# Heads, sample sums and convolution placed at other quarters of an attention stage

**Profile.** One profiled execution on the slowest core, in us unless ns is written; L12 is line 12 of the kernel. 1 busy time (PEld: TensorE's weight loads), 2 busy tenths in 40 slices (PEclk: granted clock), 3 DMA queues, 4 the chain that ended last, 5 costly groups with the idle time before them and its releaser, 6 DMA issues.

```text
span 2690.7 us, 47199 instructions
## 1 busy us (share of the span) xinstructions
PE 2601.6 (97%) x18858; PEld 2498.1 (93%) x18858; DVE 1480.6 (55%) x2052; ACT 906.3 (34%) x969; POOL 324.2 (12%) x541
## 2 busy tenths in 40 slices
PE   8999999999999999999887899999999999999998
PEld 7999999999999998886664799999999999999997
DVE  5555555555555544467777345555555555555654
ACT  5232323222232342344344433232322222222443
POOL 3000000000000120235764010000000000000222
PEclk9999999999999999999898899999999999999999
DMA  6444444444444459989998744444444444444342
GB/s 241 149 155 144 154 142 154 145 152 153 143 155 141 145 186 348 334 301 367 381 373 313 285 147 157 143 155 142 154 148 149 149 147 156 142 154 142 139 157 86
DMA packets 93543, 506.24 MB, mean 188 GB/s; under 512 B 10561, under 2 KB 10562, under 8 KB 53890
## 3 DMA queue, kind: packets, MB, share of 16 engines
q1 hardware_dynamic: 92306, 496.59, 52.3%
q0 software_dynamic: 1136, 8.32, 0.9%
HBM read 495.63 MB, written 9.23 MB: 188 GB/s over the span
## 4 chain that ended last, share of the span: by engine, by line
PE 89%; DMA 3%; ACT 2%; SPq 2%; issue 1%; POOL 1%; DVE 1%; POOLq 0%; DVEq 0%; ACTq 0%
PE bank L1670 26%; PE bank L1671 25%; PE bank L1672 25%; PE bank L1755 3%; PE bank L1756 3%; PE bank L1757 3%; PE bank L1805 2%; PE bank L1844 2%; POOL ssq L569 1%; DMA raw<-k_pool 1%; DMA raw<-v_pool 1%; DMA raw<-slabs_out 1%; SPq L476 1%; SPq L481 1%; PE bank L1830 0%
## 5 line engine op out<-in xcount | busy, mean ns | idle before, releaser
L1670 PE MATMUL bank<-x_hi,w_hi 128*128 128x320 f32 x3456 | 1071.5, 310 | 19.1 <-DVE x_lo L1116 10.1
L1671 PE MATMUL bank<-x_lo,w_hi 128*128 128x320 f32 x3456 | 1069.3, 309 | 0.0
L1672 PE MATMUL bank<-x_hi,w_lo 128*128 128x320 f32 x3456 | 1069.2, 309 | 0.0
L1099 DVE TENSOR_TENSOR w_lo<-raw,w_hi 128x2048 fp32r<-128x2048 f32 x301 | 689.4, 2290 | 298.0 <-ACT w_hi L697 278.7
L697 ACT CAST w_hi<-raw 128x2048 fp32r<-128x2048 f32 x286 | 544.3, 1903 | 794.6 <-PE bank L1672 794.5
L1670 PEld LDWEIGHTS bank<-x_hi,w_hi 128*128 128x128 f32 x3456 | 649.9, 188 | 22.4 <-issue 13.1
L1671 PEld LDWEIGHTS bank<-x_lo,w_hi 128*128 128x128 f32 x3456 | 650.1, 188 | 0.2
L1672 PEld LDWEIGHTS bank<-x_hi,w_lo 128*128 128x128 f32 x3456 | 650.0, 188 | 0.0
L1670 PE MATMUL bank<-mid_hi,w_hi 128*128 128x320 f32 x1408 | 435.3, 309 | 1.0 <-DVE w_lo L1099 1.0
L1672 PE MATMUL bank<-mid_hi,w_lo 128*128 128x320 f32 x1408 | 435.1, 309 | 0.0
L1671 PE MATMUL bank<-mid_lo,w_hi 128*128 128x320 f32 x1408 | 435.1, 309 | 0.0
(11 more groups left out here) (219 smaller groups left out, 1936.3 us busy)
## 6 DMA issues: line engine op xcount, KB each, us to landing
raw<-slabs_ffn SPq DMA_DIRECT2D x263, 1024.0 KB, 4.8
raw<-k_pool SPq DMA_DIRECT2D x128, 512.0 KB, 6.7
raw<-v_pool SPq DMA_DIRECT2D x128, 512.0 KB, 6.3
raw<-slabs_in SPq DMA_DIRECT2D x64, 512.0 KB, 7.0
raw<-slabs_ple SPq DMA_DIRECT2D x18, 1024.0 KB, 4.8
raw<-slabs_out SPq DMA_DIRECT2D x16, 1024.0 KB, 6.1
raw<-slabs_in SPq DMA_DIRECT2D x8, 1024.0 KB, 4.8
h<-x_t SPq DMA_DIRECT2D x4, 640.0 KB, 9.2
```

The costliest lines, as they stand in the source:

```text
L1099: vt.tensor_tensor(w_lo[n % 2][:, :, :], raw[n % 4][:, :].rearrange("p (k n) -> p k n", n=P), w_hi[n % 2][:, :, :].bitcast(F32), ALU.subtr ...
L1670: mm(out, w_hi[w2][:, t, :], xh, start=start, stop=False)
L1671: mm(out, w_hi[w2][:, t, :], xl, start=False, stop=False)
L1672: return mm(out, w_lo[w2][:, t, :], xh, start=False, stop=stop)
```

**Starting point.**

| what | us |
|---|---|
| median of three runs (range) | 2693.4 (2690.52 to 2694.3) |
| profiled execution, its time | 2692.69 |
| profiled execution, its span | 2690.7 |
| TensorE busy in the span | 2601.6 (97%) |
| VectorE busy | 1480.6 (55%) |
| ScalarE busy | 906.3 (34%) |
| GpSimd busy | 324.2 (12%) |

**Computes.**

```python
h = h + 0.5 * swiglu(rms_norm(h, W['g_ffn1']), ...)
u = rms_norm(h, W['g_mix']) @ W['w_in']        # q | k | v | conv value and gate
w = softmax(s1) - lam * softmax(s2)            # differential attention, 8 heads
o_attn = rms_norm(w @ v, g_subln) * 0.8        # prompt heads; samples use the paged cache
u = a * sigmoid(g)                             # conv, 1024 channels
y = depthwise_conv(concat([conv_prev, u]), w_dw, 31 taps) + b_dw
o_conv = silu(group_layer_norm(y, g_cn, b_cn)) # 8 groups of 128 channels
h = h + concat(o_attn, o_conv) @ W['w_out']
h = h + 0.5 * swiglu(rms_norm(h, W['g_ffn2']), ...)
```

**Modification.** Heads are no longer tied to the convolution's period: a head begins at the fixed quarters of `HEAD_AT` (scores), is turned one quarter later, weighed with values two later, scaled three later. The convolution's first quarter is 10 instead of 8, the value slabs move to other quarters, and GpSimd sums its sample taps in buffers of its own (`y_s`) instead of in the columns of `y_c`. The last copies into the output projection's input are regrouped.

```diff
-FIRST_CONV = GROUPS * LAG
+FIRST_VALUES = GROUPS * LAG
+FIRST_CONV = FIRST_VALUES + 2
...
-V_AT = {8: (0,), 9: (1,), 10: (2, 3), 11: (4,), 12: (5,), 13: (6, 7)}
+HEAD_AT = (11, 13, 16, 18, 21, 23, 26, 28)
+V_AT = {8: (0,), 9: (1, 2), 10: (3,), 11: (4,), 12: (5, 6), 13: (7,)}
...
             def sample_taps(c):
                 pool.wait_ge(u_done, c + 1)
+                if c >= 2:
+                    pool.wait_ge(s_rest, RESTED[c - 1])
                 if c:
-                    pool.wait_ge(ln_d, c)
-                ys = y_c[:, SEQ:NTOK].rearrange("p (s t) -> p s t", t=TS)
+                    pool.wait_ge(s_tapped, TAPPED[c])
+                ys = y_s[c % 2][:, :, :]
...
-                vt.tensor_tensor(ys, ys, y_rest[:, :, :], ALU.add).then_inc(s_rest, 1)
+                vt.tensor_tensor(ys, y_s[c % 2][:, :, :], y_rest[:, :, :], ALU.add).then_inc(s_rest, 1)
...
 (ScalarE, in the loop over quarters)
-                if r == 2:
-                    if 0 <= hd < HEADS:
-                        head_out(hd)
+                if turned_head is not None:
+                    head_exps(turned_head)
+                if ended_head is not None:
+                    head_out(ended_head)
...
-                if t == 32:
+                if t == 33:
                     conv_upper(0, 4, "conv_a")
-                if t == 33:
-                    heads_upper(0, 7, "heads_a")
-                if t == 35:
-                    conv_upper(4, 7, "conv_b")
+                if t == 34:
+                    heads_upper(0, HEADS, "heads_a")
             b = NB - 1
...
-            heads_upper(7, 8, "heads_b")
+            conv_upper(4, 7, "conv_b")
...
 (VectorE, in the loop over quarters)
+                if head_at(t - 3) is not None:
+                    head_scale(head_at(t - 3))
...
+                if r == 0 and 0 <= c - 1 < 8:
+                    taps(c - 1, 8, 13)
+                if r == 1 and 0 <= c - 1 < 8:
+                    taps(c - 1, 17, 21)
+                if r == 2 and 0 <= c - 1 < 7:
+                    sample_added(c - 1)
+                    conv_center(c - 1)
+                if turned_head is not None:
+                    head_weights(turned_head)
...
+                if begun_head is not None:
+                    head_read(begun_head)
...
-                if t == 32:
+                if t == 34:
                     conv_lower(0, 4, "conv_a")
-                if t == 33:
-                    heads_lower(0, 7, "heads_a")
                 if t == 35:
-                    conv_lower(4, 7, "conv_b")
+                    heads_lower(0, HEADS, "heads_a")
             b = NB - 1
+            conv_swish(6)
             sample_added(7)
             conv_center(7)
             out_store(b - 1)
-            heads_lower(7, 8, "heads_b")
             conv_scale(7)
+            conv_lower(4, 7, "conv_b")
...
 (TensorE, in the loop over quarters)
+                if ended_head is not None:
+                    head_values(ended_head)
                 if slabs:
                     any_half(slabs[0], 0)
+                    if ended_head is not None:
+                        head_sum(ended_head)
...
                 weigh(b, q)
+                if ended_head is not None and not slabs:
+                    head_sum(ended_head)
+                if begun_head is not None:
+                    head_scores(begun_head)
+                if turned_head is not None:
+                    head_turn(turned_head)
```

More of the change, by code:

```diff
@@ L99, in conv_step, with head_at @@
     return divmod(t - FIRST_CONV, PERIOD)
-V_AT = {8: (0,), 9: (1,), 10: (2, 3), 11: (4,), 12: (5,), 13: (6, 7)}
+HEAD_AT = (11, 13, 16, 18, 21, 23, 26, 28)
+def head_at(t):
+    return HEAD_AT.index(t) if t in HEAD_AT else None
+V_AT = {8: (0,), 9: (1, 2), 10: (3,), 11: (4,), 12: (5, 6), 13: (7,)}
 def slabs_at(t):
@@ L109, in slabs_at @@
     c, r = conv_step(t)
-    conv = (16 + 2 * c + r,) if c < 8 and r < 2 else ()
+    conv = (16 + 2 * c + r,) if 0 <= c < 8 and r < 2 else ()
     return conv + tuple(8 + j for j in V_AT.get(t, ()))
@@ L119, in splits_at @@
 def splits_at(t):
[L121 to L130, removed]
+    return slabs_at(t)[1:] + slabs_at(t + 1)[:1] if t >= 8 else slabs_at(t + 1)[:1]
 def ring_order():
@@ L249, in hymba_step @@
         y_rest = place("y_rest", [P, NB, TS])
+        y_s0 = place("y_s0", [P, NB, TS])
         x2_hi = place("x2_hi", [P, KD, NTOK], F32R, offset=qk_at)
@@ L280, in hymba_step @@
         v_buf = in_mid("v_buf", [P, NTOK])
+        y_s = [y_s0, in_mid("y_s1", [P, NB, TS])]
         in_et = region(et_at, et_at + 4 * 8 * P)
@@ L431, in hymba_step @@
         S_PARTS = ((SEQ, NTOK - TS), (NTOK - TS, NTOK))
-        XO = {"conv_a": 1, "heads_a": 2, "conv_b": 3, "heads_b": 4, "conv_c": 5, "sample_a": 6, "sample_b": 7}
+        XO = {"conv_a": 1, "heads_a": 2, "conv_b": 3, "conv_c": 4, "sample_a": 5, "sample_b": 6}
         FIRST_USE = {HEADS + 4: "conv_b", KD - 1: "conv_c", 0: "sample_b"}
@@ L936, in _ @@
             half_up(1)
-            for t in range(FIRST_CONV):
+            for t in range(FIRST_VALUES):
                 for k in splits_at(t):
@@ L941, in _ @@
             exp_scores(0, (0, 1, 4, 2, 3))
-            for t in range(FIRST_CONV, QUARTERS - GROUPS):
+            for t in range(FIRST_VALUES, QUARTERS - GROUPS):
                 it, q = divmod(t, GROUPS)
@@ L945, in _ @@
                 c, r = conv_step(t)
-                hd = c - 1
+                begun_head, turned_head, ended_head = head_at(t), head_at(t - 1), head_at(t - 2)
                 first = [2 * PROC_AT[k] + e for k in splits_at(t)[:1] for e in range(2)]
@@ L950, in _ @@
                     out_read(b - 1)
-                if r == 0 and 0 <= hd - 1 < HEADS:
-                    head_root(hd - 1)
                 if first:
@@ L957, in _ @@
                     v_copy(V_AT[t - 1][-1])
-                if t == FIRST_CONV + 7:
+                if t == FIRST_VALUES + 7:
                     out_read(0)
+                if turned_head is not None:
+                    head_exps(turned_head)
+                if ended_head is not None:
+                    head_out(ended_head)
                 exp_scores(it - 1, ((0,), (1, 4), (2,), (3,))[q])
-                if r == 2:
-                    if 0 <= hd < HEADS:
-                        head_out(hd)
-                    if 0 <= c - 1 < 7:
-                        conv_square(c - 1)
+                if r == 2 and 0 <= c - 1 < 7:
+                    conv_square(c - 1)
+                if ended_head is not None:
+                    head_root(ended_head)
                 if first:
@@ L969, in _ @@
                     copy_ET(b, "new")
-                if r == 0 and 0 <= hd < HEADS:
-                    head_exps(hd)
+                if turned_head is not None:
+                    head_copy(turned_head)
                 if r == 1:
-                    if 0 <= hd < HEADS:
-                        head_copy(hd)
                     sigmoid_tables()
-                    if c < 8:
+                    if 0 <= c < 8:
                         glu_sigmoid(c)
@@ L1501, in _ @@
                     conv_scale(c - 2)
-                if r == 1 and 0 <= hd < HEADS:
-                    head_weights(hd)
+                if head_at(t - 3) is not None:
+                    head_scale(head_at(t - 3))
                 if r == 2:
@@ L1516, in _ @@
                     out_store(b - 1)
+                if r == 0 and 0 <= c - 1 < 8:
+                    taps(c - 1, 8, 13)
+                if r == 1 and 0 <= c - 1 < 8:
+                    taps(c - 1, 17, 21)
+                if r == 2 and 0 <= c - 1 < 7:
+                    sample_added(c - 1)
+                    conv_center(c - 1)
+                if turned_head is not None:
+                    head_weights(turned_head)
+                if first:
+                    half_low(first[1])
                 if r == 0:
                     if 0 <= c - 1 < 8:
[L1519 to L1526, removed]
                         taps(c - 1, 13, 15)
-                    if c < 8:
+                    if 0 <= c < 8:
                         read_value(c)
@@ L1535, in _ @@
                     if 0 <= c - 1 < 8:
[L1536 to L1541, removed]
+                        taps(c - 1, 21, 27)
+                    if 0 <= c < 8:
                         read_gate(c)
@@ L1545, in _ @@
                     if 0 <= c - 1 < 8:
-                        taps(c - 1, 28, TAPS)
+                        taps(c - 1, 27, TAPS)
                         sample_rest(c - 1)
                 if r == 2:
[L1549 to L1554, removed]
+                    double = len(V_AT.get(t, ())) == 2
+                    if 0 <= c < 8 and not double:
                         taps(c, 0, 4)
-                    if len(V_AT.get(t, ())) == 2:
+                    if double:
                         read_v(V_AT[t][0])
@@ L1559, in _ @@
                         half_low(n)
-                    if c < 8:
```

(21 more changed lines are left out.)

**Predicted.** TensorE, then the loads, hold the stage up to about 1440 us; VectorE's work ahead of the last mean sets its end. Minus 3 in front and plus 3 at the end gave 2693 us, range 2684 to 2701.

**Effect.** Slower: a run takes 1.2% more time than it did.

The changed kernel took 2724.43 us (median of four runs, 2720.27 to 2725.42) against 2693.27 us: ratio 1.0119, 95% interval 1.0107 to 1.0131. That is 32 us slower (0.0119 x 2693), outside the forecast range of 2684 to 2701 and on the side that got 0.26. The profiled execution took 2720.27 us, its span is 2718.3 us. Over the span TensorE and VectorE are busy as long as before (2603.9 against 2601.6 us, 1477.4 against 1480.6), so what was added is waiting.

A forecast was written before the change was run, and what follows sets the result against it.

The forecast's parts named there:

- the side that got 0.26: Whole kernel: slower by over 0.2%, chance 0.26; within 0.2% got 0.42, faster by over 0.2% got 0.32.
- the loads and TensorE bound the loop: Up to about 1440 us TensorE holds the stage while quarters carry two slabs, then the loads; neither gains much.
- little is to be had at quarters 8 to 13: One slab, about 7 us of TensorE, leaves these quarters; bytes stay and only a little of the DMA gap closes.
- the scores of quarter 31 come 3 us earlier: Last scores of the stage at about 1428 instead of 1431.23: minus 3.
- the last head's two waits: End of stage, 1450 to 1470: TensorE's waits of 7.9 us for weights and 5.4 us for squares both go.
- VectorE's work from quarter 32 to the last add takes 33 us: End of stage: 7.5 + 5.9 + 6.4 + 13.6, about 33 us, starting near 1440, with 2 to 4 us of waits.
- its forecast (1502.1 against 1476 to 1477): Last channel's add, ahead of its mean: forecast to start at 1476 to 1477, against 1473.7 before.
- this work displaces 13 us of head waits at about par: End of stage: 13 us of head waits replaced by vector work, plus 3 there, minus 3 in front.
- plus 3 for the end: End of stage: the last add at 1476 to 1477 against 1473.7; everything behind it shifts with it.
- the forecast's two other cases: Last mean: at 1484 if gate slab and GpSimd's taps come late, 2702 us; at 1465 if VectorE runs ahead, 2684.
- one slab that comes back at these quarters: One slab, about 7 us of TensorE, taken from quarters 8 to 13 and repaid at quarters 31 and 32.
- My strongest way to slower: End of stage: gate slab and GpSimd's taps come later than thought and VectorE reaches the mean at 1484: 2702 us.

**Why the prediction was wrong.**

The main cause: the convolution begins two quarters later and therefore ends two quarters later. Its last two slabs and the vector work of its last channel group now lie behind the scores of quarter 31 (the last quarter that scores keys) and ahead of that group's mean, with little left beside them to hide behind. By the program TensorE weighs the values of quarter 36 only behind that mean, and a ring buffer with values comes free only by weighing; while TensorE stood still at 1490 to 1500 us the DMA share was 0.65, after 0.99 in the ten microseconds before. The mean started 28 us later (1502.4 against 1474.4) and the kernel became 32 us slower. With only the convolution and the value slabs put back at their old quarters the kernel took 2694.3 us, ratio 1.0013 to the kernel before instead of 1.0119; with three head operations (turn, sum, root) put back in their order as well, 0.9994.

Point by point:

- That the loads and TensorE bound the loop, and that little is to be had at quarters 8 to 13: the scores of quarter 14 began at 1203.7 instead of 1205.5. This held.
- That the scores of quarter 31 come 3 us earlier: this step failed. They came 14 us later. I had treated the heads' new quarters as work moved out of the end for nothing, and read in the diff where the heads go, not whom they stand in front of. ScalarE's root of a head stands ahead of the split of a half-slab, and TensorE's sum and turn of a head behind the weighing of the values. Where a head ends in a quarter without a slab (15, 18 and 30), weighing, sum, root and split form one chain, at whose end VectorE waits 5 to 6 us; at 15 VectorE's read of the new scores and TensorE's next scores hang on it too, and these wait 6.0 us. From quarter 14 to quarter 31 TensorE waits 14.9 us ahead of scores, against 1.5 before. With the order of turn, sum and root alone put back the kernel took 2709.6 us, ratio 1.0077: 11 us of the 32. With the convolution at its old quarters the same order is worth only 5 us, so its price depends on which quarters the heads fall on.
- That the heads cost nothing in the loop at their new quarters (a term that the forecast did not have): with everything put back but the heads' quarters, the sample buffers and the smaller moves around them, the scores of quarter 31 still start about 7 us later than before (1439.3 against 1431.2, less 0.8 for the profiles' start). The 11 us gained behind them, 32.2 us to the last mean instead of 43.1, give that back: ratio 0.9994. So without the last head's two waits (7.9 and 5.4 us) the end was 11 us shorter, but nothing of it was left at the end of the kernel. Why the loop lost those 7 us was not tried; TensorE's waits from quarter 14 to quarter 31 say where: 5.1 us for a head's weights, for which it did not wait before, and 4.9 instead of 1.5 us ahead of scores, against 7.1 instead of 11.9 us for loads.
- That VectorE's work from quarter 32 to the last add takes 33 us: this term held. It ran from 1460.2 to 1502.3, 42 us, of which it waited 7.1, 5.4 of them for the last gate slab; so 35 us of work. What was wrong was the other end of that sum: it began at 1460 and not near 1440. Of the 26 us by which the add missed its forecast (1502.1 against 1476 to 1477) 20 are this late start, some 4 longer waits and 2 the work. The scores of quarter 31 came 17 us later than forecast, and VectorE's quarter 31 took the rest; it now carries a slab.
- That this work displaces 13 us of head waits at about par: this failed in size. I set plus 3 for the end; the two kernels with the three head operations in their old order, convolution at 10 and at 8, differ by 20.8 us at the last mean and by 22 us in time. I compared the new vector work with the kernel before, where the last head's waits had already lengthened that stretch, when the fair comparison was with a kernel that has moved its heads and left its convolution alone: 32 us from the scores of quarter 31 to the last mean against 53. The sum had a slip besides: it put the add 3 us later, and by the forecast's two other cases (mean at 1484 for 2702 us, at 1465 for 2684) the time follows the mean, so the 3 us taken off for the earlier scores were not due and it gives 2696.
- How much of those 53 us is VectorE: in the kernel with that order put back, the taps of the last group cut to 32 of 256 columns, and the heads' lower part and a swish moved behind the add, TensorE's wait for the last mean fell from 10.1 to 1.4 us and the ratio from 1.0077 to 1.0032. So about 12 of the 22 us are vector work ahead of that one mean. The other 10 or so are argued, not shown: quarters 31 and 32 now carry a slab each, so that TensorE is busy 34 us instead of 20 between the scores of quarter 31 and the last mean, VectorE waits 3.9 to 5.4 us for the gate of the second, and quarter 33 has the mean of the group before, which waits 2.7 us. The forecast named one slab that comes back at these quarters, where it is two, and its sum for the end held VectorE's work alone.
- A convolution that begins one quarter later, with the same order put back, took 2703.6 us, ratio 1.0046, between the starts at quarter 8 and at quarter 10 (1.0077). That is what a cause at the end of the stage asks for.
- My strongest way to slower named the right mechanism, the gate slab and VectorE reaching the mean late, but with 1484 instead of 1502. It gave 2702 us, just outside the range, which ended at 2701 and held no delay in the loop, on top of which the one at the end would come.

In the kernel whose last group's taps covered 32 of 256 columns, cutting the columns eightfold did not cut the time of a tap eightfold: starts of successive taps went from 0.47 us apart on average (0.39 to 0.54) to 0.18. The Trainium skill (VectorE: DVE Perf Modes, The TRN2 errata) gives an fp32 tensor_tensor on N elements as (N + 151)/0.96 ns. For the 256-column add that ends the taps an estimate from it is 0.424 us, and the eight such adds of the changed kernel took 0.424 us on average, so the trace agrees. The constant part of that formula is, by estimate, some 0.16 us per instruction. The taps are another instruction; in this trace the 32-column ones start no closer than 0.16 us, and the 64-column sample taps, where each needs the one before, take 0.32 us each (14 in 4.46 us).

**What to carry to other kernels.**

When work is moved to a later slot of a software pipeline (here: by two quarters), its whole period moves, so ask first what then runs in the last period, on every engine, and compare with a kernel that has made the other moves but not this one; the waits that a change removes do not by themselves pay for the work that it puts in their place (13 us of waits removed here, and 32 us lost). In an engine with a fixed order, an operation that waits for another engine (a root for a sum) holds up what stands behind it, also where a third engine needs that (the split of the next slab; 11 us here): look at which operation it was put in front of, quarter by quarter. A last mean, or any event that frees buffers, is a good yardstick: read its time in every run.

**What the runs showed that I had not expected.**

- The time of all eight kernels followed the start of one small operation, the last group's mean, to within 4 us. Counted from each profile's scores at quarter 8, it came at 386.7, 389.8, 390.3, 396.6, 398.8, 408.3, 413.1 and 418.8 us, and the ratios to before were 0.9994, 1.0013, 1 (the kernel before), 1.0032, 1.0046, 1.0077, 1.0099 and 1.0119. One microsecond there costs about one at the end (28.5 us between the kernel before and the changed one, against 32 in the time).
- The order of three head operations was worth 11 us with the convolution at quarter 10 and 5 us with it at quarter 8, with the same instructions.
- TensorE paid for some of its idle time twice: behind the 6.0 us wait at quarter 16, the 32 matmuls of the scores took 3.64 us instead of the 1.93 of other quarters, at a granted clock of 0.50, which is its level of 1.2 GHz. In the window 1490 to 1500 of the changed kernel, where it was 1.29 us busy, the granted clock was 0.60, a mix of its levels of 1.2 and 2.4 GHz.
- VectorE's taps were slower while GpSimd worked. From 1100 to 1500 us of the changed kernel, successive 256-column taps start 0.40 us apart where GpSimd is idle (68 pairs, 0.39 to 0.40) and 0.47 us apart on average where it is busy (116 pairs); before it is the same (0.40 and 0.47). Of the last group's taps all but the last six began while GpSimd was at its sample taps.
